# Turning the residual in two halves, each between products, in front of the dense block and of layer 1

**Profiler page.** How to read it: one execution, slowest core, us unless ns; L and a number is a source line. 1 busy time by engine, 2 the same in 40 slices (tenths; PEclk the granted TensorE clock), 3 DMA queues, 4 the chain that set the end, 5 groups by cost and what they waited for, 6 DMA issues and landing times.

```text
span 1528.7 us, 17764 instructions
## 1 busy us (share of the span) xinstructions
PE 1502.6 (98%) x7134; PEld 1252.3 (82%) x7134; DVE 1191.6 (78%) x959; ACT 1011.5 (66%) x971; POOL 50.6 (3%) x63
## 2 busy tenths in 40 slices
PE   9999999999999999999999999999999999999997
PEld 8888788887888888888888888888888888888885
DVE  5656755556566669888888888889889889898896
ACT  6555543335465577777777777777777777777774
POOL 1000000000000045000000000000000000000100
PEclk9999999999999999999999999999999999999999
DMA  9833565545643549999999999999999999999992
GB/s 353 334 119 105 171 205 185 176 158 186 199 145 105 181 177 423 388 359 403 366 355 397 374 364 386 389 372 373 384 376 362 389 379 367 394 361 367 421 386 101
DMA packets 96487, 460.03 MB, mean 301 GB/s; under 512 B 7656, under 2 KB 13304, under 8 KB 53392
## 3 DMA queue, kind: packets, MB, share of 16 engines
q1 hardware_dynamic: 91632, 444.58, 77.2%
q10 hardware_dynamic: 3312, 9.46, 1.6%
q0 software_dynamic: 1456, 4.79, 0.8%
HBM read 447.79 MB, written 11.01 MB: 300 GB/s over the span
## 4 chain that ended last, share of the span: by engine, by line
PE 94%; DVE 2%; ACT 1%; issue 1%; DMA 1%; SPq 0%; ACTq 0%; DVEq 0%
PE A L430 20%; PE A L432 20%; PE A L431 20%; PE DN L430 8%; PE DN L432 8%; PE DN L431 8%; PE T L1792 2%; PE DN L1578 1%; PE T L430 1%; PE T L432 1%; PE T L431 1%; DMA xs<-in_x 1%; PE A L1554 1%; PE T L1563 1%; PE A L1551 0%
## 5 line engine op out<-in xcount | busy, mean ns | idle before, releaser
L405 DVE TENSOR_TENSOR wlo<-raw,whi 128x2048 fp32r<-128x2048 f32 (+2 forms) x335 | 754.0, 2260 | 161.0 <-ACT whi L398 160.5
L398 ACT ACTIVATE whi<-raw 128x2048 fp32r<-128x2048 f32 (+2 forms) x335 | 632.4, 1895 | 218.2 <-PE A L432 120.2
L430 PE MATMUL A<-whi,heTh 128*128 128x512 f32 x672 | 266.3, 396 | 0.0
L432 PE MATMUL A<-whi,heTl 128*128 128x512 f32 x672 | 262.2, 390 | 0.0
L431 PE MATMUL A<-wlo,heTh 128*128 128x512 f32 x672 | 261.8, 390 | 0.0
L405 DVE TENSOR_TENSOR wlo_more<-raw,whi_more 128x2048 fp32r<-128x2048 f32 x84 | 192.2, 2288 | 40.0 <-ACT whi_more L398 39.7
L398 ACT ACTIVATE whi_more<-raw 128x2048 fp32r<-128x2048 f32 x84 | 161.0, 1917 | 34.6 <-PE A L432 18.4
L430 PE MATMUL A<-whi,hTh 128*128 128x512 f32 (+2 forms) x448 | 174.3, 389 | 4.7 <-DVE hTl L941 1.9
L432 PE MATMUL A<-whi,hTl 128*128 128x512 f32 (+2 forms) x448 | 170.0, 379 | 0.0
L431 PE MATMUL A<-wlo,hTh 128*128 128x512 f32 (+2 forms) x448 | 169.9, 379 | 0.0
L430 PE MATMUL DN<-whi,aTh 128*128 128x512 f32 x376 | 148.0, 394 | 8.2 <-DVE aTl L1325 8.2
(11 more groups left out here) (317 smaller groups left out, 1754.8 us busy)
## 6 DMA issues: line engine op xcount, KB each, us to landing
raw<-in_moe_w_gate SPq DMA_DIRECT2D x112, 1024.0 KB, 7.4
raw<-in_moe_w_up SPq DMA_DIRECT2D x112, 1024.0 KB, 7.5
raw<-in_moe_w_down SPq DMA_DIRECT2D x112, 1024.0 KB, 7.4
raw<-in_w_in SPq DMA_DIRECT2D x22, 1024.0 KB, 7.2
raw<-in_dense_w_down SPq DMA_DIRECT2D x11, 1024.0 KB, 4.9
raw<-in_dense_w_gate SPq DMA_DIRECT2D x10, 1024.0 KB, 5.1
raw<-in_dense_w_up SPq DMA_DIRECT2D x10, 1024.0 KB, 5.2
raw<-in_w_out SPq DMA_DIRECT2D x8, 1024.0 KB, 5.0
```

The lines of the kernel that those rows point to most:

```text
L398: nc.scalar.activation(split_slot(u, e)[0][:, :n], raw[:, u % R, :n], ACT.Copy).then_inc(hi_done, 1)
L405: nc.vector.tensor_tensor(lo[:, :n], raw[:, u % R, :n], hi[:, :n].bitcast(F32), ALU.subtract).then_inc(lo_done, 1)
L430: nc.tensor.matmul(o, hi, wh, start=start, stop=False)
L432: return nc.tensor.matmul(o, lo, wh, start=False, stop=stop)
```

**Timings so far.**

| what | before |
|---|---|
| median of 3 runs | 1532.04 us (1531.16 to 1532.19) |
| profiled execution | 1530.93 us, its span 1528.7 us, granted clock 0.996 |
| busy, TensorE / VectorE / ScalarE | 1502.6 / 1191.6 / 1011.5 us |
| chain that ended last | PE 94%, DVE 2%, ACT 1%, issue 1%, DMA 1% |
| one high split (L398, mean) | 1895 ns |
| one low split (L405, mean) | 2260 ns |

**Task.**

```python
for l in range(DEPTH):                       # DEPTH = 2
    h = rms_norm(x, g_attn_norm[l])
    proj = h @ w_in[l]                       # 1024 columns in
    ...                                      # two attention branches, gates
    merged = g_mla * (o_mla @ w_br_mla[l]) + g_swa * (o_swa @ w_br_swa[l])
    x = x + merged @ w_out[l]
    h = rms_norm(x, g_ffn_norm[l])
    if l % 2 == 0:                           # layer 0: dense, 2816 wide
        x = x + (silu(h @ w_gate) * (h @ w_up)) @ w_down
    else:                                    # layer 1: 8 experts, 3584 wide, top 2
        x = x + moe_swiglu(h, w_router, w_gate, w_up, w_down)
return rms_norm(x, g_final)
```

**Patch.** The turn of the residual is split into two halves of two banks each. In front of the dense block the first half is turned between the last products of the two token blocks of the output projection; in front of layer 1 it is turned between the third and the fourth of the last sums of the dense block. The second half is turned between the two token blocks of the next unit. VectorE makes the low part of the first half ahead of the sums of the second half, and ScalarE makes the high part of one more weight unit ahead of the root in front of the dense block.

```diff
--- before.py
+++ after.py
@@ -737,6 +737,7 @@
                 lead.to(at[l, "ffn"] + 2)
                 if l == 0:
                     norm_high(2, G_FFN)
+                    lead.to(at[0, "ffn"] + 3)
                     root(2)
                     lead.to(at[0, "ffn"] + 4)
                     act.wait_ge(norm_inv, NORM_AT[2])
@@ -946,7 +947,7 @@
             nc.vector.memset(eps[:], EPS).then_inc(ones_set, 1)
             for l in range(DEPTH):
                 if l:
-                    norm_low(1, G_LAYER + G_ATTN)
+                    norm_low(1, G_LAYER + G_ATTN, range(2, 4))
                 else:
                     for i in range(2):
                         turned_low(2 * i, 2 * i + 2)
@@ -1154,15 +1155,17 @@
                     lead.to(u + 3)
                     if l:
                         first.to(UM + n + 1)
+                    elif n:
+                        norm_low(2, G_FFN, range(2))
                     for b in range(NB):
-                        if l and n and b == 0:
-                            dve.wait_ge(half_out, 1)
+                        if n and b == 0:
+                            dve.wait_ge(half_out, l + 1)
                         else:
                             dve.wait_ge(unit_used, u + 1)
                         c = xs[:, b, n * N:(n + 1) * N]
                         nc.vector.tensor_tensor(c, OUT[n][b][:], c, ALU.add).then_inc(x_added[l], 1)
                 if l == 0:
-                    norm_low(2, G_FFN)
+                    norm_low(2, G_FFN, range(2, 4))
                     invert(2)
 
                     u0 = at[0, "ffn"]
@@ -1202,6 +1205,8 @@
                                 c = xs[:, b, h * N:(h + 1) * N]
                                 dve.wait_ge(x_added[0], 4 * g)
                                 nc.vector.tensor_tensor(c, bank[:], c, ALU.add).then_inc(x_added[0], 1)
+                                if g == DG and i == 1:
+                                    norm_low(1, G_LAYER + G_ATTN, range(2))
                     dve.wait_ge(x_added[0], X_DENSE)
 
 
@@ -1388,9 +1393,9 @@
 
         @block.tensor
         def _(pe):
-            def turn_x(n, x_there, halves):
-
-                for i in range(4):
+            def turn_x(n, x_there, halves, fills):
+
+                for i in fills:
                     if i % 2 == 0:
                         pe.wait_ge(x_there, halves[i // 2])
                     for kk in range(2):
@@ -1417,6 +1422,17 @@
                 for b in range(NB):
                     block_of(u, b, kt0, kt, total, n, hi, lo, banks[b])
 
+
+            def last_projected(l, b, kks):
+
+                u = at[l, "out"] + 3
+                if b == 0:
+                    pe.wait_ge(lo_done, u + 1)
+                for kk in kks:
+                    wh, wl = split_tile(u, kk, N)
+                    last = product(OUT[1][b][:], hTh[:, 4 + kk, b * P:(b + 1) * P], hTl[:, 4 + kk, b * P:(b + 1) * P],
+                                   wh, wl, False, kk == 3)
+                return last
 
             def stir(count):
 
@@ -1441,8 +1457,6 @@
             pe.wait_ge(ones_set, 1)
             stir(12)
             for l in range(DEPTH):
-                if l:
-                    turn_x(1, x_added[0], (X_DENSE - 2, X_DENSE))
                 for g, (c0, n) in enumerate(PROJ):
                     u = at[l, "in"] + 2 * g
                     if g == 2:
@@ -1453,7 +1467,11 @@
                             first_unit(u + h, n)
                             continue
                         pe.wait_ge(norm_lo, split_of(l, 4 * (h + 1)))
-                        columns(u + h, 4 * h, 4, KD, n, hTh, hTl, A[2 * (g % 2):])
+                        banks = A[2 * (g % 2):]
+                        block_of(u + h, 0, 4 * h, 4, KD, n, hTh, hTl, banks[0])
+                        if l and g == h == 0:
+                            turn_x(1, x_added[0], (X_DENSE - 2, X_DENSE), range(2, 4))
+                        block_of(u + h, 1, 4 * h, 4, KD, n, hTh, hTl, banks[1])
 
                 pe.wait_ge(proj_act[l], 2)
                 pe.wait_ge(proj_dve[l], 2)
@@ -1637,12 +1655,11 @@
                 projected(1, 0)
                 projected(0, 1)
                 if l == 0:
-                    projected(1, 1)
-                    turn_x(2, x_added[0], (2, 4))
-                    pe.wait_ge(norm_lo, split_of(2, 4))
+                    last_projected(0, 0, range(4)).then_inc(half_out, 1)
+                    turn_x(2, x_added[0], (2, 4), range(2))
+                    last_projected(0, 1, range(4)).then_inc(unit_used, 1)
 
                     u0 = at[0, "ffn"]
-                    pe.wait_ge(x_added[0], 4)
                     for j in range(DG + 1):
                         n = min(N, FF - j * N)
                         u = u0 + group_at(j)
@@ -1651,7 +1668,10 @@
                                 pe.wait_ge(silu_done[0], NB * j)
                             for h in range(2):
                                 pe.wait_ge(norm_lo, split_of(2, 4 * (h + 1)))
-                                columns(u + h, 4 * h, 4, KD, n, hTh, hTl, A)
+                                block_of(u + h, 0, 4 * h, 4, KD, n, hTh, hTl, A[0])
+                                if j == h == 0:
+                                    turn_x(2, x_added[0], (2, 4), range(2, 4))
+                                block_of(u + h, 1, 4 * h, 4, KD, n, hTh, hTl, A[1])
                         if j:
                             m = min(N, FF - (j - 1) * N)
                             if 1 < j < DG:
@@ -1685,15 +1705,9 @@
                                         last.then_inc(unit_used, 1)
                                     elif k == kt - 1:
                                         last.then_inc(down_done, 1)
-
-
-            def last_projected(b, kks):
-
-                for kk in kks:
-                    wh, wl = split_tile(UM - 1, kk, N)
-                    last = product(OUT[1][b][:], hTh[:, 4 + kk, b * P:(b + 1) * P], hTl[:, 4 + kk, b * P:(b + 1) * P],
-                                   wh, wl, False, kk == 3)
-                return last
+                                    if j == DG and i == 2:
+                                        turn_x(1, x_added[0], (X_DENSE - 2, X_DENSE), range(2))
+
 
             def turn_rows(h, b):
 
@@ -1711,15 +1725,14 @@
                 if h:
                     last.then_inc(logits_done, 1)
 
-            pe.wait_ge(lo_done, UM)
-            last_projected(0, range(4)).then_inc(half_out, 1)
+            last_projected(1, 0, range(4)).then_inc(half_out, 1)
             pe.wait_ge(x_added[1], 2)
             for b in range(NB):
                 turn_rows(0, b)
-            last_projected(1, range(2))
+            last_projected(1, 1, range(2))
             pe.wait_ge(x_added[1], 3)
             turn_rows(1, 0)
-            last_projected(1, range(2, 4)).then_inc(unit_used, 1)
+            last_projected(1, 1, range(2, 4)).then_inc(unit_used, 1)
             pe.wait_ge(wr_gained, 1)
             logits(0, 0)
             logits(1, 0)
```

**Forecast.** TensorE was taken to set the time, holding 94% of the chain of waits. No gain at the dense block and a 2.9 us loss at layer 1 were summed as +3.0 us, so 1535.0 us; range 1531.0 to 1537.5.

**Effect.** Run time stayed within half a per cent, up by 0.24%.

| what | before | changed |
|---|---|---|
| median of 20 runs, side by side | 1530.89 us (1529.03 to 1532.71) | 1534.51 us (1533.04 to 1536.61) |
| ratio to before, 95% interval | | 1.0024 (1.0017 to 1.0030) |
| profiled execution, its span | 1530.93 us, 1528.7 us | 1533.30 us, 1531.2 us |
| busy, TensorE / VectorE / ScalarE | 1502.6 / 1191.6 / 1011.5 us | 1502.5 / 1191.6 / 1011.3 us |

What follows compares the result with a forecast made beforehand.

Steps and rivals of the forecast that it cites:

- At most about 2.5 us can be won: Both turns of the residual: 6.9 us lie between products, 32 transposes fill some 4.4, so at most about 2.5 us gain.
- The dense block: In front of the dense block: first half hides, reciprocal slips to 191.4 us, third weight unit ready at 194.0; gain none.
- Layer 1: In front of layer 1: first half not turned before 369.58 us; first block still starts near 372.93 us.
- The second half at 375.8: Layer 1: second half's low part at 379.1 us, second unit's low split behind it ends at 381.4; loss 2.9 us.
- The sum: Whole kernel, dense block and layer 1 together: +3.0 us, so 1535.0 us; same 0.50, slower 0.44.
- The other side: VectorE and ScalarE finish the second half fast enough that neither split is waited for: about 2 us won, 1530.0 us; faster 0.06.

**Why the prediction was right.**

The main cause: in front of layer 1 the second half of the residual is turned 4.9 us later than before, between two blocks of the next unit, and VectorE keeps the low split of the weight unit behind it waiting until that half is done. TensorE then waits 1.82 us for this unit, and 0.8 us of turning stand in its stream; the second unit starts at 381.30 us instead of 378.52. With only this part of the change the kernel took 1.0028 of before, with only the dense block's part 0.9994, and with the same halves but the splits taken out from behind them 0.9995. In the traces the change lost 2.89 us from the dense block's last unit to the first scores of layer 1's attention, and 0.82 us with the splits moved: 2.07 us are the order of the splits, and the rest is the size of the turning in the stream.

1. *At most about 2.5 us can be won, since the turning itself fills 4.4 of the 6.9 us.* This bound was too low, though no kernel passed it. The 4.4 us are near the length of the four entries (1.03 and three times 1.09 us), which counts the end of a half's last transpose, and that end overlaps a product that follows. Between products a half takes 0.8 us of TensorE's stream (176.96 to 177.75, 183.34 to 184.14, 375.72 to 376.51), so four take 3.2 us, and by this estimate some 3.7 us stood to be won. The best kernel measured, with the splits out of the way, won 0.86 us between two points that each trace has, the first product of the output projection's last unit and the first scores of layer 1's attention (the marks, below).

2. *The dense block: the first half hides, but root and reciprocal slip, and the third unit comes no earlier; gain none.* The reciprocal was forecast at 191.4 us and came at 191.07, the third unit at 194.0 and came at 193.61 with 1.02 us of wait in front. With this part alone the trace was 0.34 us shorter than before. The high split put ahead of the root was done at 187.36 us and was not used sooner, since the low split of that unit (191.26) waited for the reciprocal behind the root. With that low split moved ahead of the reciprocal 1.68 us were won up to the dense block's last unit, instead of 0.32: the gain was there, and the queue behind the late reciprocal took it.

3. *Layer 1: the first half can't be turned before the sums at 369.5 us, and the first block starts as before.* It started at 372.86 us against 372.93. The list of waits shows a new wait of 1.4 us for the sums, yet it is worth nothing, as this start shows: the last sum's six products, which stood in front of the turn before, now run behind it while the first half's low part is made.

4. *The second half at 375.8, its low part at 379.1, the second unit's low split at 381.4 us; loss 2.9 us.* The trace has 375.72, 378.96 and 381.16. The unit after it started 2.8 us later than before, and the first scores came 2.89 us later. In the profiled kernel with this part alone the loss was 2.9 us once a fall of the clock is set apart.

5. *The sum, 3.0 us, so 1535.0 us.* The median was 1534.51 us, 3.6 us (2.6 to 4.6) above that of the kernel before; between the marks of the profiled executions it was 2.57 us. That the time came within 0.5 us is in part luck: the sum started from 1532.04 us, the median of three executions, and side by side the kernel before took 1530.89, while the rise was 0.6 us larger. The chances did not follow the sum: with +3.0 us in it the forecast still gave "same" 0.50 and "slower" 0.44, and it names no width for "same". The measured interval (1.0017 to 1.0030) lies wholly above 1.

6. *The other side: if no split is waited for, about 2 us are won.* The price was too high. With the splits moved 0.86 us were won between the marks, and the timed ratio of 0.9995 (0.9986 to 1.0004) can't be told from none. The reason is in front of layer 1: the first block could not start earlier, and the second half's turn came into the stream behind it. That place costs about 0.8 us even with no wait for a split, against 1.7 us won at the dense block.

What stays open is the distance between the timed loss (3.6 us) and that of the profiled executions (2.5 us). The granted clocks point to TensorE's clock. Of the 20 executions of the changed kernel, ten had a mean granted clock of 0.996 or 0.997 and a median of 1533.66 us, and ten had 0.994 or 0.995 and a median of 1535.73 us. The profiled one, at 0.996, is of the quicker ten. Of 24 executions of the kernel before, timed with the experiments, 23 had 0.996 or more, with a median of 1531.08 us. So at the higher clocks the difference is about 2.6 us, as between the marks. With only the part in front of layer 1 four of eight executions had 0.995 or less, with the dense block's part alone one of eleven, with the splits moved two of eleven. That the clock falls more often behind the new waits fits this, but where it fell in the timed executions is not recorded, so it is not shown.

The Trainium skill's page "DVE: scalar operands, raw-bit mode, write accounting and state across instructions" (section "Flops that outlive an instruction") calls the queue of VectorE one in-order queue. The trace agrees: VectorE stood idle for 3.30 us with a split ready to run, because a later half's low part stood ahead of it.

**What to carry to other kernels.**

Work that is moved later takes along all that stands behind it in an engine's order: before a step is put behind a block of products, look what else waits in the queues of the engines that finish it, and move that ahead. A gap is worth only what is idle in it, and a half that can't start earlier gains nothing from being split: in front of layer 1 the second half's turn then cost its 0.8 us of TensorE's stream. Judge a wait by the start of the next common piece of work, not by its entry in the list of waits: the 1.4 us for the sums cost nothing, and of a 1.8 us wait taken away 1.03 us came back one unit later.

**What the runs showed of the hardware that was not expected.**

The granted TensorE clock fell behind short waits in one trace. With only the part in front of layer 1, TensorE was idle for 1.41, 0.79 and 1.82 us between 368.3 and 381.5 us, with products between the waits; from 383.31 us on products came 0.43 us apart instead of 0.23, at a granted clock of 0.50 (1.2 GHz) between 383 and 386 us, and from 386.57 us on they were at full speed (2.4 GHz) again. It cost 1.6 us, nearly as much as the longest of these waits. In the changed kernel the same waits (1.42, 0.80 and 1.82 us) were followed by no fall in its profiled execution. The Trainium skill's page "TensorE: Matmul & The Clock Gate" (section "What's actually happening") says that the clock has these two levels and goes by how busy the array has lately been; the 0.50 of that stretch agrees with the lower of them.

The clock falls elsewhere too, and not equally in all traces: between 540 and 565 us, where TensorE runs the small products of layer 1's routing, it was 0.86 before and in the changed kernel, and 0.80 with the dense block's part alone and with the splits moved. Compared with before, these two took 1.0 and 1.39 us longer from the first scores to the experts' first products, more than the 0.34 and 0.86 us that they had won between the marks. A difference of about 1 us between two profiled executions has to be read between marks that leave such a stretch out.
